# State-space decays: a guard of the diagonal blocks alone, and the token's sum as the bias of the exponential

## The diff under test

VectorE's guard now covers the 128 columns of each diagonal block alone, as the minimum of the sum and the source token's sum, with no subtraction. ScalarE takes the exponential with the negated sum of the source token as the bias of each partition: once for each diagonal block, from `seg`, and once for the rest of each block row, straight from `acsb`. That makes seven activations a head in place of one. The negated sums `natok` are made once, ahead of the loop. ScalarE's load of `acsb` now also waits for its own exponentials of two passes earlier, whose counter begins at 3, and ScalarE waits for `acsb` itself.

```diff
+        natok = nega[:, P:2 * P]
...
                     act.wait_ge(seg_done, t * 2 + 1)
+                    act.wait_ge(exp_done, t * 2 + 1)
                     act.dma_start(acsb[:, j * 2 * T:(j + 1) * 2 * T].rearrange("p (h t) -> p h t", h=2),
...
                     for hh in range(2):
                         act.wait_ge(seg_done, t * 2 + hh + 2)
-                        sg = seg[:, hh * 1280:(hh + 1) * 1280]
-                        act.activation(sg, sg, ACT.Exp).then_inc(exp_done, 1)
+                        if hh == 0:
+                            act.wait_ge(acs_in, t * 16 + 16)
+                        for s, (o, w) in enumerate(SEG):
+                            minus = natok[:, bass.ds(t * 2 + (s * 32 + hh), 1)]
+                            sg = seg[:, hh * 1280 + o:hh * 1280 + o + w]
+                            ins = act.activation(sg[:, 0:P], sg[:, 0:P], ACT.Exp, bias=minus)
+                            if w > P:
+                                a = j * 2 * T + hh * T
+                                ins = act.activation(sg[:, P:w], acsb[:, a + (s + 1) * P:a + T], ACT.Exp, bias=minus)
+                        ins.then_inc(exp_done, 1)
...
             v.tensor_copy(atok[:, :], B4[:, P:2 * P]).then_inc(dt_v, 1)
+            v.tensor_scalar(natok, B4[:, P:2 * P], -1.0, None, ALU.mult).then_inc(dt_v, 1)
...
                         for s, (o, w) in enumerate(SEG):
-                            ins = v.tensor_scalar(seg[:, hh * 1280 + o:hh * 1280 + o + w],
-                                                  acsb[:, j * 2 * T + hh * T + s * P:j * 2 * T + (hh + 1) * T],
-                                                  atok[:, bass.ds(t * 2 + (s * 32 + hh), 1)], 0.0,
-                                                  ALU.subtract, ALU.min)
+                            a = j * 2 * T + hh * T + s * P
+                            ins = v.tensor_scalar(seg[:, hh * 1280 + o:hh * 1280 + o + P], acsb[:, a:a + P],
+                                                  atok[:, bass.ds(t * 2 + (s * 32 + hh), 1)], None, ALU.min)
                         ins.then_inc(seg_done, 1)
                     for hh in range(2):
-                        v.wait_ge(exp_done, t * 2 + hh + 1)
+                        v.wait_ge(exp_done, t * 2 + hh + 4)
...
+            act.sem_inc(exp_done, 3)
```

More of the change, by code:

```diff
@@ L1904, in ssm_tensor @@
                 ins.then_inc(dt_t, 1)
-            pe.wait_ge(dt_v, 8)
+            pe.wait_ge(dt_v, 9)
             for g in range(SSM_GROUPS):
@@ L2064, in ssm_vector @@
                     ins.then_inc(cb_done, 1)
-            v.wait_ge(dt_v, 8)
+            v.wait_ge(dt_v, 9)
             v.wait_ge(cb_done, 16)
```

## The program it belongs to

```python
def ssd_scan(x, bm, cm, dt_raw, dt_bias, a_log):
    A = -jnp.exp(a_log.astype(f32))
    dt = jax.nn.softplus(dt_raw.astype(f32) + dt_bias.astype(f32))
    ...
    causal = jnp.tril(jnp.ones((L, L), dtype=bool))

    def step(state, inp):
        xk, bk, ck, dtk = inp
        acs = jnp.cumsum(dtk * A, axis=1)
        seg = acs[:, :, None, :] - acs[:, None, :, :]
        decay = jnp.exp(jnp.where(causal[None, :, :, None], seg, -jnp.inf)).reshape(bsz, L, L, G, J)
        xdt = (xk * dtk[..., None]).reshape(bsz, L, G, J, p_dim)
        cb = jnp.einsum("blgn,bsgn->blsg", ck, bk)
        y_intra = jnp.einsum("blsg,blsgj,bsgjp->blgjp", cb, decay, xdt)
        ...
```

## Where the time went without the edit

| | |
|---|---|
| median of 3 executions | 2878.89 us (2875.52 to 2879.94) |
| profiled execution, its own time | 2877.35 us |
| its span in the trace | 2875.5 us |
| TensorE matmul busy, whole span | 2643.7 us (92%) |
| VectorE busy, whole span | 1116.0 us (39%) |
| ScalarE busy, whole span | 1052.2 us (37%) |
| in the stretch 174 to 234 us, four passes: TensorE, VectorE, ScalarE busy | 55.59, 53.45, 32.05 us of 60 |

### Its profile

The page is one execution under the profiler, slowest core; times in us unless marked ns, Lnnn a source line. Parts: engine busy times, 40 slices in busy tenths (PEclk is TensorE's granted clock), DMA queues, the critical chain, the costliest instruction groups (busy, mean ns, idle before and its releaser), DMA issues.

```text
span 2875.5 us, 34839 instructions
## 1 busy us (share of the span) xinstructions
PE 2643.7 (92%) x12308; PEld 2017.6 (70%) x12308; DVE 1116.0 (39%) x1843; ACT 1052.2 (37%) x1526; POOL 929.4 (32%) x403
## 2 busy tenths in 40 slices
PE   4999959899998999998999998999999999899997
PEld 2667627587776866555787775688767887677775
DVE  6688842433334546562211115563212111521112
ACT  3255543432223335563432224732342223332231
POOL 1233304244344320003344343301203444343442
PEclk8999979999999999999999999999999999999999
DMA  6355403255554210001223231200102333132231
GB/s 239 118 173 173 170 23 102 95 190 187 179 190 148 95 45 16 16 16 59 88 88 102 88 103 51 81 23 30 59 12 91 103 103 110 46 103 85 88 102 51
DMA packets 66105, 276.18 MB, mean 96 GB/s; under 512 B 7345, under 2 KB 7729, under 8 KB 58321
## 3 DMA queue, kind: packets, MB, share of 16 engines
q1 hardware_dynamic: 54720, 201.66, 21.3%
q10 hardware_dynamic: 11280, 73.08, 7.1%
HBM read 272.54 MB, written 2.16 MB: 96 GB/s over the span
## 4 chain that ended last, share of the span: by engine, by line
PE 80%; DVE 9%; issue 5%; ACT 4%; DMA 1%; POOL 1%; DVEq 0%; ACTq 0%; POOLq 0%
PE G L274 31%; PE STAT_G L274 31%; PE STAT_G L357 2%; PE B L274 2%; PE B L1936 1%; PE B L932 1%; PE B L1641 1%; DVE tn L1882 1%; PE B L755 1%; DMA mod_first<-in_modw 1%; PE NRM L969 1%; PE STAT_G L950 1%; PE B L1261 1%; DVE pr L1094 1%; DVE nb L1069 1%
## 5 line engine op out<-in xcount | busy, mean ns | idle before, releaser
L263 POOL TENSOR_TENSOR w_lo<-raw,w_hi 128x1024 fp32r<-128x1024 f32 x375 | 899.5, 2409 | 1851.7 <-ACT w_hi L255 1843.2
L255 ACT ACTIVATE w_hi<-raw 128x1024 fp32r<-128x1024 f32 x375 | 385.6, 1051 | 514.0 <-DVE mod_w L313 193.5
L274 PE MATMUL G<-h_hi,w_hi 128*128 128x512 f32 x944 | 379.6, 402 | 7.2 <-DVE yc_lo L442 2.2
L274 PE MATMUL STAT_G<-h_hi,w_hi 128*128 128x512 f32 x928 | 373.1, 402 | 11.1 <-POOL w_lo L263 2.7
L274 PE MATMUL G<-h_lo,w_hi 128*128 128x512 f32 x944 | 373.9, 396 | 0.0
L274 PE MATMUL G<-h_hi,w_lo 128*128 128x512 f32 x944 | 373.8, 396 | 0.0
L274 PE MATMUL STAT_G<-h_lo,w_hi 128*128 128x512 f32 x928 | 368.4, 397 | 0.0
L274 PE MATMUL STAT_G<-h_hi,w_lo 128*128 128x512 f32 x928 | 368.1, 397 | 0.0
L274 PEld LDWEIGHTS G<-h_hi,w_hi 128*128 128x128 f32 x944 | 177.7, 188 | 55.2 <-issue 5.8
L274 PEld LDWEIGHTS STAT_G<-h_hi,w_hi 128*128 128x128 f32 x928 | 175.4, 189 | 58.4 <-issue 10.0
L274 PEld LDWEIGHTS G<-h_lo,w_hi 128*128 128x128 f32 x944 | 177.8, 188 | 43.2 <-issue 1.7
(11 more groups left out here) (428 smaller groups left out, 3594.3 us busy)
## 6 DMA issues: line engine op xcount, KB each, us to landing
raw<-in_units SPq DMA_DIRECT2D x375, 512.0 KB, 3.4
mod_w<-in_modw ACTq DMA_DIRECT2D x48, 1024.0 KB, 4.8
mod_first<-in_modw ACTq DMA_DIRECT2D x8, 1024.0 KB, 22.2
acsb<-acs ACTq DMA_DIRECT2D x16, 512.0 KB, 3.5
cw<-in_cw ACTq DMA_DIRECT2D x2, 2048.0 KB, 7.8
x<-in_x SPq DMA_DIRECT2D x1, 2048.0 KB, 11.9
out<-x SPq DMA_DIRECT2D x1, 2048.0 KB, 6.3
const<-in_crow ACTq DMA_DIRECT2D x1, 512.0 KB, 5.0
```

The source lines that it names most:

```text
L255: act.activation(w_hi[s][:, :], raw[s][:, :], ACT.Identity).then_inc(hi_done, 1)
L263: pool.tensor_tensor(w_lo[s][:, :], raw[s][:, :], w_hi[s][:, :].bitcast(F32), ALU.subtract).then_inc(lo_done, 1)
L274: ins = pe.matmul(out[0:m, :], a[s][:, k * P:k * P + m], b[:, c], start=(n == 0 and q == 0), stop=(n == len(blocks) - 1 and q == 2))
```

## On the chip

Change in run time: +2.1%.

The changed kernel takes 2937.91 us (median of 4 executions, 2936.89 to 2939.21) against 2878.69 us: a ratio of 1.0208, 95% interval 1.019 to 1.0225. It is 59.2 us slower, where some 25 us were forecast, and lies above the range of 2889 to 2926 us.

A forecast was written before the change was run, and what follows sets the result against it. TensorE's and VectorE's rounds were taken as tied, with a longer ScalarE chain paid in full. Exponentials ending 1.3 to 2.5 us later, less 0.3 and 0.2, at 1.6 us over sixteen passes cost 26 us: 2904 us, range 2889 to 2926.

The forecast's parts named there:

- The term for the activations: ScalarE's exponentials in each pass: fourteen take 3.8 to 5.0 us against 2.46 for two, so they end 1.3 to 2.5 us later.
- the start of the exponentials: ScalarE in each pass: narrower guards let the exponentials start at most 0.3 us earlier, held behind the table load.
- the stages behind the exponentials: Behind the exponentials in each pass: these stages are TensorE's, so 1.6 us a pass reaches the end, 26 us over sixteen.
- The tie: State-space loop: TensorE's and VectorE's rounds equally long; a shorter VectorE pass gains almost nothing, a longer ScalarE chain costs in full.

## Afterwards

### Why the direction was right and the size wrong

**The main cause.** One exponential of 1280 columns a head became seven short ones with a bias column, and ScalarE's exponentials stand in the closed chain of every pass: output product, convolution, SiLU, exponentials, decay products, token scaling, output product. The exponentials took 4.85 us in place of 2.46. With the two side effects below removed (by a table load ahead of the waits, and by matmuls that nobody reads in TensorE's idle time) the kernel still took 2907.33 us, so the exponentials alone are 30 of the 59 us, at 1.88 us a pass. With eight activations over the same columns, and the same two removed, it took 2895.77 us. The other 29 us are the late table load and what follows from it: the early load takes 25 us off the changed kernel, and the filled idle time another 5.4 us. In the other order the filled idle time takes 12 us and the early load 18.6 us, so the two cannot be priced apart.

**The term for the activations held, with some luck in its bounds.** The prediction put fourteen exponentials at 3.8 to 5.0 us and the net at 0.8 to 2.0 us a pass, 26 us in all. Measured were 4.85 us, 1.88 us a pass and 30 us. The upper bound took 0.31 us for an exponential of 128 columns and no overlap, the lower one took off 0.09 us of overlap for each neighbour. The overlap is there, but such an exponential took 0.387 us, since its bias is a column, and the two errors of the upper bound nearly cancel. The Trainium skill, "ScalarE: Activation LUTs", section "What ACT_TABLE_LOAD costs", puts an activation with a column as bias at about 280 ns + 0.833 ns a column, 93 ns more than one without, and 93 ns of overlap between neighbours; for 128 columns that is an estimate of 387 ns, and the trace agrees.

**The step that failed: the start of the exponentials.** The prediction took the table load to stay where it was, right behind the SiLU, and credited the narrower guards with a start up to 0.3 us earlier. In the changed kernel the load waits for VectorE's guards of the first head, since an instruction with that wait now stands ahead of it, and the exponentials start later: 2.48 us behind the SiLU in the mean where it was 2.08, and up to 3.26 us. A one-column exponential right behind the SiLU, which pulls the load forward, took the kernel from 2937.91 to 2912.76 us.

**Why the late load was worth 25 us: follow-ups that the prediction did not have.** It priced the stages behind the exponentials as unchanged; in the changed kernel they took 1.02 us a pass more at the output product and 0.71 us more behind it.

- TensorE idles longer ahead of the output product, 2.70 to 4.08 us from the second pass on where it was about 1.1, and its granted clock in the loop falls from 0.99 to 0.91. An output product that had been 2.40 us, at a granted clock of 1.00, then takes up to 4.54 us, at 0.50; ten of fifteen passes have a slow one. Filling the idle time with matmuls brought the clock in the loop to 1.00 and 12 us back with the late load, 5.4 us with the early one.
- A late output product moves VectorE's multiplication into `ybuf` into the time of GpSimd's subtraction of weights (two operations one behind the other, once a pass), and it takes up to 2.55 us in place of 0.69. A product that is late at full clock does the same: in the first pass of the three kernels with added matmuls the multiplication took 2.4 to 2.7 us. The Trainium skill, "SBUF — State Buffer", section "SBUF: two separate sides", says that GpSimd and VectorE hold a shared pair of ports as an exclusive lock, which blocks a VectorE instruction with two SBUF inputs against a GpSimd operation that reads SBUF. The trace agrees: this instruction, whose inputs are both in SBUF, ends 0.55 us behind GpSimd's operation each time that it begins during one (21 times in eight traces), and the convolution beside it, which reads PSUM, took 0.80 us as before. No run here moved GpSimd's work away, so that the ports are the cause is not shown by an experiment.
- Where `ybuf` is not held, GpSimd holds the next pass's first guard, for 1.1 to 1.4 us in place of 0.28. That guard was held before the change too, beneath the table load; now the load waits for it. So the 0.40 us is a mean of passes with a held guard and passes with a held `ybuf`. With TensorE's idle time filled nearly every guard is held, and the late load costs 0.95 us a pass (a first exponential 3.00 us behind the SiLU, and 2.05 us with the early load as well).

**The tie is not tested alone.** The prediction held that a shorter VectorE pass alone gains almost nothing. With narrow guards and the old two exponentials a pass took 16.05 us, longer than the 15.38 before by what the late table load cost, so this kernel can't show it. The rows bound it: before the change the table load ended 1.93 us behind the start of the SiLU and the exponentials began at 2.08 us, so an earlier guard had 0.15 us a pass to give at that place.

**What the range lacked.** It was made of the price of the activations alone. In a round that is tied between TensorE and the chain through VectorE and ScalarE, TensorE idles as soon as that chain grows, and the loss of clock is then part of the sum: of the 3.87 us that a pass grew by, 1.75 us stood in the exponentials and what hides beneath them, 0.40 us ahead of them, 1.02 us at the output product and 0.71 us behind it.

### What to carry to other kernels

Splitting an activation multiplies its fixed part (here 0.19 us from start to start with a bias column, beside 0.83 ns a column), so before splitting one, count how many instructions stand in the chain that closes the loop; the work that VectorE was spared here, 10.3 us of its busy time, did not pay for it. In these kernels a table load stood right ahead of the instruction that needs it, behind any instruction with a wait ahead of that; where the loop alternates between two tables, a one-column activation ahead of the waits keeps the load hidden (the exponentials then began 2.05 us behind the SiLU in place of 2.48). When a round is tied, look at what a longer wait does to TensorE's granted clock and to the order of VectorE and GpSimd before multiplying a difference by the number of passes.

### What was unexpected

The clock fell at idle times much shorter than those of the changed kernel: with eight activations TensorE idled only 1.8 to 2.1 us in most passes, and five of the fifteen had a slow output product all the same. The kernel before, with 0.87 to 1.18 us, had none in the loop until its last pass, and the one with two exponentials and a late load, with 1.6 to 1.9 us, had none either. Which pass is hit isn't settled by the idle time alone: in the changed kernel the pass behind 4.08 us of idle time and the one behind 3.06 us at 234.75 us were slow, and the one at 254.57 us, also behind 3.06 us, was not. With the early load, 2.7 to 3.0 us of idle time gave three slow ones in fifteen. What decides it stays open.
